# Second mixer of a two-block layer: blocks in another order, decay sums in two fp32r parts, causal tile pairs only, key products on VectorE

### Which function is being tuned?

```python
proj = h @ w_in                      # gq, gk, gv, gg, ga (16 wide), dq, dk, dv
log_a = log_sigmoid(ga @ w_alpha_up + b_alpha) / 16
# gated linear attention, per head: b = cumsum(log_a) along time
#   o_i = sum_{j<=i} (sum_d q_id k_jd exp(b_id - b_jd)) v_j
o_a = rmsnorm(gla(gq, gk, gv, log_a), gla_norm) * silu(gg)
# differential attention, causal, with a linear distance bias
o_b = (softmax(q1 k1 + bias) - lam * softmax(q2 k2 + bias)) @ dv
o = concat([o_a, rmsnorm(o_b, diff_norm) * (1 - lambda_init)])
return o @ w_o
```

### What does the change do?

1. Block order in the second mixer: gqk, gv0, gg0, gv1, gg1, dqk (4), dv (2), o2 (4). Linear-attention heads 0 to 2 go beside gg0, gv1, gg1, head 3 beside dv0, and the differential heads begin beside dv1. PSUM banks of side work and blocks change to suit.
2. The decay sums: log_a is split into `la_hi` and `la_lo` (fp32r) once, and the 0/1 matrices are copied to fp32r; two parts times 1024 columns per head and half. The eighth level's matrix of zeros goes; its place in the 1024 columns takes the sum for the cross term. The diagonal of the scores is a plain q times k.
3. The bias of the gate is a 17th row of the low-rank weights, against a row of ones, in place of a matmul of its own.
4. Scores of causal attention (first layer), retention and differential attention are computed for the three kept tile pairs of four; `dist` and `decay` are stored so.
5. The key products of linear attention move from GpSimd to VectorE; GpSimd's copies of log_a and q go (TensorE reads them in place). The sum over levels is three adds in place of a reduce.

The diff, cut to its core:

```diff
-                 ("gqk", 2), ("dqk", 4), ("gv", 2), ("gg", 2), ("dv", 2), ("o2", 4),
+                 ("gqk", 2), ("gv0", 1), ("gg0", 1), ("gv1", 1), ("gg1", 1), ("dqk", 4), ("dv", 2), ("o2", 4),
...
-                        mm = pe.matmul(ps[:, 5, t * SEQ:t * SEQ + SEQ], qst[:, t * P:t * P + P], tiles_a[:, bass.ds(8 + h, 1), :],
-                                       start=True, stop=True)
+                        mm = pe.matmul(ps[:, 5, t * P:t * P + (t + 1) * P], qst[:, t * P:t * P + P],
+                                       tiles_a[:, bass.ds(8 + h, 1), 0:(t + 1) * P], start=True, stop=True)
...
-                            mm = pe.matmul(ps[:, 4, jt * SEQ:jt * SEQ + SEQ], kst[:, d * SEQ + jt * P:d * SEQ + jt * P + P],
-                                           tiles_b[:, bass.ds(2 * h + d, 1), :], start=(d == 0), stop=(d == 1))
+                            mm = pe.matmul(ps[:, 4, jt * SEQ:SEQ + jt * P], kst[:, d * SEQ + jt * P:d * SEQ + jt * P + P],
+                                           tiles_b[:, bass.ds(2 * h + d, 1), jt * P:SEQ], start=(d == 0), stop=(d == 1))
...
             def low_rank(c):
 
-                if c == 0:
+                if c == 1:
                     pe.wait_ge(S("alpha_in"), 32)
-                    for t in range(NT):
-                        pe.matmul(ps[:, 6 + t, :], gaT[:, t * P:t * P + P], area_g[0:16, 0:512], start=True, stop=False)
-                        mm = pe.matmul(ps[:, 6 + t, :], ones[0:1, :], area_g[0:1, 512:1024], start=False, stop=True)
+                    pe.wait_ge(S("g_ga"), 1)
+                    for t in range(NT):
+                        mm = pe.matmul(ps[:, 6 + t, :], gaT[:, t * P:t * P + P], area_g[0:17, 0:512], start=True, stop=True)
                     mm.then_inc(S("g_z"), 1)
 
-            for n in range(2):
-                if n:
-                    pe.wait_ge(S("g_ga"), 1)
-                rows_block(base["gv"] + n, 1 - n, side=low_rank if n else nothing)
-
-
-            ke, qe = area_g[:, 0:LW], area_g[:, LW:2 * LW]
-            sT, cross, la_h = temp[:, 0:512], temp[:, 512:768], temp[:, 768:1024]
+            rows_block(base["gv0"], 1, side=low_rank)
...
             def linear_attention(c, h):
+                bank = gla_bank(h)
                 if c in (0, 4):
                     t = c // 4
-                    if t == 0:
-                        pe.wait_ge(S("g_la"), h + 1)
+                    if t == 0 and h == 0:
+                        pe.wait_ge(S("g_sums"), 1)
+                        pe.wait_ge(S("g_la"), 1)
                     else:
-                        pe.wait_ge(S("g_sT"), 3 * h + 1)
-                    la = la_h[:, t * P:t * P + P]
-                    for n in range(2):
-                        pe.matmul(ps[:, 4 + n, :], la, sums_m[:, n * 512:n * 512 + 512], start=True, stop=True)
-                    pe.matmul(ps[:, 6, 0:P], la, sums_m[:, LW + t * P:LW + t * P + P], start=True, stop=True)\
-                        .then_inc(S("g_sum"), 1)
+                        pe.wait_ge(S("g_sT"), 3 * h + t)
+                    at = slice(t * 512 + h * P, t * 512 + h * P + P)
+                    for la in (la_hi, la_lo):
+                        for n in range(2):
+                            cols = slice(n * 512 * (1 + t), n * 512 * (1 + t) + 512)
+                            mm = pe.matmul(ps[:, bank + n, :], la[:, at], sums_r[:, cols], start=(la is la_hi), stop=(la is la_lo))
+                    mm.then_inc(S("g_sum"), 1)
                 if c in (2, 6):
                     t = c // 4
+                    cs = slice(t * P, t * P + P)
                     pe.wait_ge(S("g_q"), 2 * h + t + 1)
-                    pe.wait_ge(S("g_k"), 2 * h + t + 1)
                     for n in range(LEVELS):
-                        mm = pe.matmul(ps[:, 4 + n // 4, n % 4 * P:n % 4 * P + P], ke[:, n * P:n * P + P],
-                                       qe[:, n * P:n * P + P], start=True, stop=True)
-                    mm.then_inc(S("g_score"), 1)
+                        pe.matmul(ps[:, bank + n // 4, n % 4 * P:n % 4 * P + P], ke[:, n * P:n * P + P],
+                                  qe[:, n * P:n * P + P], start=True, stop=True)
+                    pe.matmul(ps[:, bank + 1, 3 * P:4 * P], tiles_b[:, 4 + h, cs], tiles_b[:, h, cs], start=True, stop=True)\
+                        .then_inc(S("g_score"), 1)
                     if t == 1:
-                        pe.matmul(ps[:, 6, P:2 * P], cross[:, 0:P], cross[:, P:2 * P], start=True, stop=True)\
+                        pe.matmul(ps[:, bank + 2, P:2 * P], cross[:, 0:P], cross[:, P:2 * P], start=True, stop=True)\
                             .then_inc(S("g_cross"), 1)
             def linear_out(h):
 
+                bank = out_bank(h)
                 pe.wait_ge(S("g_sT"), 3 * h + 3)
+                if h:
+                    pe.wait_ge(S("rows5"), h)
                 v = [gv[:, jt, h * SEQ:(h + 1) * SEQ] for jt in range(NT)]
-                pe.matmul(ps[:, 7, 0:SEQ], sT[:, 0:P], v[0], start=True, stop=True)
-                pe.matmul(ps[:, 7, SEQ:], sT[:, P:SEQ], v[0], start=True, stop=False)
-                pe.matmul(ps[:, 7, SEQ:], sT[:, SEQ + P:], v[1], start=False, stop=True).then_inc(S("g_o"), 1)
-
-            pe.wait_ge(S("second_in"), 16)
-            for h in range(G_HEADS):
+                pe.matmul(ps[:, bank, 0:SEQ], sT[:, 0:P], v[0], start=True, stop=True)
+                pe.matmul(ps[:, bank, SEQ:], sT[:, P:SEQ], v[0], start=True, stop=False)
+                pe.matmul(ps[:, bank, SEQ:], sT[:, SEQ + P:], v[1], start=False, stop=True).then_inc(S("g_o"), 1)
+
+            for h, name in enumerate(gla_blocks):
                 def side(c):
                     if c == 0 and h:
                         linear_out(h - 1)
                     linear_attention(c, h)
-                    if h == G_HEADS - 1 and c in (5, 7):
-                        j = (c - 5) // 2
-                        turn_group(5, rows_d, j, 7, G_HEADS - 1, evicted=j)
-                rows_block(base["gg"] + h, 1 - h % 2, side=side)
-
-
-
-            q_h, diff, dT = temp[:, 512:1024], temp[:, 0:512], temp[:, 1024:1536]
+                rows_block(base[name], h % 2, side=side)
+
+            pe.wait_ge(S("g_sT"), 9)
+            pe.wait_ge(S("rows5"), 2)
+            with pe.Fori(0, 2) as i:
+                for k in range(2):
+                    cols_block(base["dqk"] + 2 * i + k, 1 - k)
...
             def diff_attention(pos):
-                if pos == 0:
-                    pe.wait_ge(S("turned5"), 2)
+                if pos == 1:
                     linear_out(G_HEADS - 1)
-                if pos == 2:
-                    turn_group(5, rows_d, 2, 6, 3, evicted=2)
-                if pos == 3:
-                    turn_group(5, rows_d, 3, 7, 4)
-                for h in at(pos, 4):
+                for h in at(pos, 6):
                     pe.wait_ge(S("d_p"), h + 1)
-                    pe.wait_ge(S("turned5"), max(3, 3 + h))
+                    pe.wait_ge(S("turned5"), 3)
                     for kt, t in ((0, 0), (0, 1), (1, 1)):
-                        mm = pe.transpose(ps[:, 6, kt * SEQ + t * P:kt * SEQ + t * P + P],
-                                          diff[:, t * SEQ + kt * P:t * SEQ + kt * P + P], ident)
+                        mm = pe.transpose(ps[:, 2, kt * SEQ + t * P:kt * SEQ + t * P + P],
+                                          diff[:, (t + kt) * P:(t + kt + 1) * P], ident)
                     mm.then_inc(S("d_turn"), 1)
-                for h in at(pos, 0):
-                    pe.wait_ge(S("d_q"), h + 1)
+                for h in at(pos, 2):
+                    if h:
+                        pe.wait_ge(S("turned5"), 4)
+                    else:
+                        pe.wait_ge(acc_freed, base["dv"] + 1)
                     for c in range(2):
                         for t in range(NT):
-                            mm = pe.matmul(ps[:, 4 + c, t * SEQ:t * SEQ + SEQ], q_h[:, c * SEQ + t * P:c * SEQ + t * P + P],
-                                           tiles_a[:, 8 + 2 * h + c, :], start=True, stop=True)
+                            mm = pe.matmul(ps[:, c, t * P:t * P + (t + 1) * P], tiles_a[:, 2 * h + c, t * P:t * P + P],
+                                           tiles_a[:, 8 + 2 * h + c, 0:(t + 1) * P], start=True, stop=True)
                     mm.then_inc(S("d_score"), 1)
+                if pos in (2, 3, 4):
+                    turn_group(5, rows_d, pos - 2, 2, pos - 1, evicted=pos - 2)
+                if pos == 5:
+                    pe.wait_ge(S("d_top"), 1)
+                    turn_group(5, rows_d, 3, 0, 4)
...
+            def last_gla(c):
+                if c == 1:
+                    pe.wait_ge(acc_freed, base["dv"] + 1)
+                    linear_out(G_HEADS - 2)
+                linear_attention(c - 1, G_HEADS - 1)
+
+            rows_block(base["dv"], 2, side=last_gla)
+            rows_block(base["dv"] + 1, 3, side=diff_attention)
...
```

(203 more changed lines are left out.)

178 lines of the change are left out of this document (91 added, 87 removed).

### What did one profiled run look like?

The page is one execution under the profiler, slowest core; times in us unless marked ns, Lnnn a source line. Parts: engine busy times, 40 slices in busy tenths (PEclk is TensorE's granted clock), DMA queues, the critical chain, the costliest instruction groups (busy, mean ns, idle before and its releaser), DMA issues.

```text
span 2656.9 us, 37345 instructions
## 1 busy us (share of the span) xinstructions
PE 2613.7 (98%) x13344; PEld 2301.9 (87%) x13344; DVE 1601.9 (60%) x1640; ACT 1306.6 (49%) x1545; POOL 85.1 (3%) x61
## 2 busy tenths in 40 slices
PE   8999999999999999999999999998999999999998
PEld 7988888888888888888888889887789999998887
DVE  5558755556655554544555665587677777776555
ACT  5445655554445444444444454554655544444444
POOL 0000000000000000000000000121000000000000
PEclk9999999999999999999999999999999999999999
DMA  7665665676666666667666666543456666666664
GB/s 243 199 199 167 183 186 169 186 211 225 198 197 191 198 198 198 200 196 202 195 201 204 195 190 190 166 134 121 153 180 203 200 199 197 202 201 203 202 203 157
DMA packets 233286, 507.67 MB, mean 191 GB/s; under 512 B 15829, under 2 KB 18229, under 8 KB 232436
## 3 DMA queue, kind: packets, MB, share of 16 engines
q1 hardware_dynamic: 231712, 499.31, 62.1%
q0 software_dynamic: 1360, 7.21, 0.8%
q10 hardware_dynamic: 132, 0.03, 0.0%
HBM read 504.39 MB, written 2.10 MB: 191 GB/s over the span
## 4 chain that ended last, share of the span: by engine, by line
PE 95%; DVE 3%; ACT 2%; issue 0%; DVEq 0%; ACTq 0%
PE ps L372 21%; PE ps L373 21%; PE ps L374 21%; PE ps L361 18%; PE ps L362 9%; DVE wlo L1317 1%; PE ps L439 1%; ACT whi L853 1%; PE ps L734 0%; PE ps L742 0%; PE ps L675 0%; DVE temp L1750 0%; ACT hT L900 0%; PE ps L507 0%; PE ps L796 0%
## 5 line engine op out<-in xcount | busy, mean ns | idle before, releaser
L1317 DVE TENSOR_TENSOR wlo<-raw,whi 128x1024 fp32r<-128x1024 f32 x944 | 1172.8, 1246 | 982.2 <-ACT whi L853 974.7
L853 ACT ACTIVATE whi<-raw 128x1024 fp32r<-128x1024 f32 x944 | 997.3, 1058 | 1273.9 <-PE ps L374 894.5
L361 PE MATMUL ps<-hT,whi 128*128 128x512 f32 x2304 | 757.9, 383 | 6.2 <-DVE wlo L1317 4.1
L372 PE MATMUL ps<-whi,hT 128*128 128x512 f32 x1792 | 696.2, 388 | 5.9 <-ACT big L958 2.4
L373 PE MATMUL ps<-wlo,hT 128*128 128x512 f32 x1792 | 681.9, 381 | 0.0
L374 PE MATMUL ps<-whi,hT 128*128 128x512 f32 x1792 | 681.5, 380 | 0.0
L362 PE MATMUL ps<-hT,wlo 128*128 128x256 f32 x2304 | 628.1, 273 | 0.0
L361 PEld LDWEIGHTS ps<-hT,whi 128*128 128x128 f32 x2304 | 435.5, 189 | 68.5 <-issue 4.7
L362 PEld LDWEIGHTS ps<-hT,wlo 128*128 128x128 f32 x2304 | 442.9, 192 | 0.1
L372 PEld LDWEIGHTS ps<-whi,hT 128*128 128x128 f32 x1792 | 340.6, 190 | 56.2 <-issue 3.4
L373 PEld LDWEIGHTS ps<-wlo,hT 128*128 128x128 f32 x1792 | 340.9, 190 | 48.6 <-issue 2.6
(11 more groups left out here) (246 smaller groups left out, 1079.3 us busy)
## 6 DMA issues: line engine op xcount, KB each, us to landing
raw<-w_ffn_in SPq DMA_DIRECT2D x352, 512.0 KB, 3.7
raw<-w_in SPq DMA_DIRECT2D x304, 512.0 KB, 4.2
raw<-w_ffn_out SPq DMA_DIRECT2D x176, 512.0 KB, 4.5
raw<-w_o_ret SPq DMA_DIRECT2D x32, 512.0 KB, 4.7
raw<-w_out SPq DMA_DIRECT2D x32, 512.0 KB, 4.7
raw<-w_o SPq DMA_DIRECT2D x32, 512.0 KB, 3.6
raw<-w_o_attn SPq DMA_DIRECT2D x16, 512.0 KB, 3.7
resid<-x SPq DMA_DIRECT2D x8, 256.0 KB, 5.9
```

The costliest lines, as they stand in the source:

```text
L361: pe.matmul(acc, whi[:, c % SLOTS, f], in_turn(hT[:, kt, :, :]), start=(kt == 0), stop=False)
L372: pe.matmul(acc, hi, w_hi, start=start, stop=False)
L853: act.activation(whi[:, c % SLOTS, :], raw[:, c % SLOTS, :], ACT.Copy).then_inc(hi_ready, 1)
L1317: dve.tensor_tensor(wlo[:, c % SLOTS, :], raw[:, c % SLOTS, :], whi[:, c % SLOTS, :].bitcast(F32), ALU.subtract).then_inc(lo_ready, 1)
```

### What were the times without the change?

| | |
|---|---|
| median of 3 runs | 2659.38 us (2658.95 to 2660.38) |
| span of the profiled execution | 2656.9 us |
| PE busy | 2613.7 us (98%) |
| PE weight loads busy | 2301.9 us (87%) |
| DVE (VectorE) busy | 1601.9 us (60%) |
| ACT (ScalarE) busy | 1306.6 us (49%) |
| POOL (GpSimd) busy | 85.1 us (3%) |
| HBM read | 504.39 MB, 191 GB/s over the span |
| chain that ended last, by engine | PE 95%; DVE 3%; ACT 2% |
| POOL key product, 128x1024, x8 | 3326 ns each |
| DVE query product, 128x1024, x8 | 1226 ns each |
| DVE cross product, 128x128, x8 | 2462 ns each |
| DVE reduce 128x1024 to 128x128, x8 | 1961 ns each |

### What happened to the run time?

The edit saved 0.93% of the run time.

The changed kernel took 2634.16 us (median of 4 runs, 2633.88 to 2634.47). The kernel before took 2659.16 us on the same chip. The ratio is 0.9907, with a 95% interval of 0.9895 to 0.9918: 25.0 us less.

What follows compares the result with a forecast made beforehand. TensorE was taken to bound the kernel, with 95% of the span on its path. From 2659.4 us, 15.4 us of its work and 7 us of waiting go and 3 us of new waits come: 2640 us, range 2630 to 2651.

Steps and rivals of the forecast that it cites:

- TensorE sets the end: Whole kernel: 95% of the span lies on TensorE's path; other engines' time counts only through waits of TensorE.
- The sizes of the terms of TensorE's work: Matmul work leaving TensorE: decay sums 8.5 us, dropped causal score pieces 5.2 us, bias matmuls 1.7 us; together 15.4 us.
- The wait at the first transposes goes, 7 us with its clock: Last linear-attention head meeting mixed rows' first transposes: moved into second dv block, 7 of 8 to 9 us should go.
- Waits and clock, net 4 us (7 us gained, 3 us of new waits): Second mixer: 7 us gained at the first transposes, clock included, less 3 us for waits the new order makes.
- the three new waits that were priced at 3 us: Low-rank gate needed one block earlier, dqk blocks waiting for third head, second dv chunk for last dqk eviction; 3 us.
- The chain to the level scores does not grow with the key products on VectorE: Linear attention: key products add about 1.1 us of VectorE per half, but its cross product beside GpSimd should shrink.

### Why was the prediction right, and where it was not?

The main cause of the 25.0 us is work that TensorE no longer does: with all of it put back (decay sums in fp32 with their 128 extra columns, a one-row bias matmul, the fourth tile pair of all causal scores) and everything else of the change kept, the kernel took 2649.3 us in place of 2634.2, so this work is worth 15.1 us. The second cause is what is left when that work is back and the key products are on GpSimd again: 2650.3 us were measured against 2660.0 for the kernel before, 9.8 us. What is left is the block order with its banks, three adds in place of a reduce, and less side work on the other engines (kept tile pairs only, products of 896 in place of 1024 columns, no copies on GpSimd). How the 9.8 us divide between the order and the lighter side work was not tested. Part of it is also chance of the clock: between the two profiled executions 1.7 us lie in the va blocks of the first layer, whose code is the same and where only the execution of the kernel before fell to half clock.

- *TensorE sets the end.* Right. It made 95% of the chain in both profiles, and work put back on it showed as 15.1 us, or 14.6 us by the ratios to the kernel before on each chip, of the 15.4 us that its start-to-start times gave. The Trainium skill, in "TensorE: Matmul & The Clock Gate" (Wait — 56ns, not 53.3ns?), has 215.7 ns between back-to-back matmuls of 512 columns at full clock; this trace agrees with 0.216 us. The Trainium skill, in "FP8 and Floating Point Precision" (TensorE Precision Notes), says that true fp32 takes four passes; 0.86 us against 0.216 us agrees.
- *The sizes of the terms of TensorE's work.* Nearly right. A decay-sum step fell from 1.94 to 0.92 us, 1.02 us in place of 1.07. The first attention's blocks lost 1.7 us and retention's 1.7 us, as 8 x 0.215 us each said. The sums alone, back in fp32, cost only 4.4 us of the 6.9 expected; of 6.3 us by the measured steps the blocks showed 5.5.
- *The wait at the first transposes goes, 7 us with its clock.* This is the step that failed. It began with a reading of the old trace: of the 6.8 us for which TensorE stood in the 26 us there, only 4.39 us were the wait at the first transposes, and 2.4 us were a wait of the first weight matmul of o2; of the 7.0 us of all transposes 2.6 us stood in the third o2 block. The wait at the first transposes is 4.58 us now and was 4.39 us; the releaser alone changed, from the gating of the rows to an eviction that stands behind 4.6 us of other work in VectorE's order. The half clock at the same place was not gone either: 6.8 us in the profiled execution, 3.4 us before, and 3.4 us again behind the same wait with the key products on GpSimd. When the eviction was put first, two waits of together 3.5 us stood three chunks on, and the kernel took 2633.7 us, 0.5 us less, which its executions (2631.3 to 2635.3 us) don't tell from nothing. When in the kernel before the gating came one chunk earlier, the dv block gained 5.6 us, the next gave back 4.6 (3.0 us of waiting gone, 1.7 us lost again to a further stretch of half clock), and 2657.1 us were measured beside 2659.3. Taking the sum of a wait and its clock as what its removal brings was wrong both times.
- *Waits and clock, net 4 us (7 us gained, 3 us of new waits).* Too small. The kernel with TensorE's work and GpSimd's key products put back, which keeps the new order, was 9.8 us faster than the one before. Its profile has 4.0 us less idle time in the mixer (422.23 - 408.61 = 13.6 us against 17.7) and two stretches of 3.4 us at half clock in place of four, about 3.1 us by the time that TensorE worked in them. That is 7.1 of the 8.6 us between the two profiled executions; the other 1.5 us are not attributed. Of the three new waits that were priced at 3 us, the changed kernel's profile shows one, 1.7 us ahead of the dqk blocks. In the changed kernel the waits that went are those beside o2: TensorE's waits in those four blocks were 10.7 us and are 5.0 us. The last scores and transposes now lie six chunks earlier, ahead of the need of o2's second half; that this is what ended three waits of 3.8 us in its first block is argued from the program order, and no run tested it alone.
- *The chain to the level scores does not grow with the key products on VectorE.* Right, and more than that. It shrank: VectorE's 128x128 cross product fell from 2.46 to 0.28 us. But the prediction gave this no price. With the keys alone back on GpSimd the kernel took 2638.3 us, 4.1 us more; with the fp32 sums back as well the keys cost only 1.0 us. By the four blocks with linear attention beside them it is 3.2 and 1.5 us. In the first such step the shorter sums had used up the slack in which GpSimd's product used to hide: TensorE waited 0.66 us there with the short sums and not at all with the long ones.

The error of 5.8 us (2640 forecast, 2634.2 measured) is thus the term of waits and clock, mis-sized: 4 us were forecast, 9.8 us measured, and in the main at another place than the one named. That the total came out within 6 us owes something to luck, as the wait that was to bring 7 us is still there.

### What carries over to other kernels?

Where one engine sets the end, price its work by start-to-start times and count it one for one; that held within 1 us in 15. A wait is another thing: before counting it as gain, follow the engine that ends it and ask whether it has less to do or is only asked at another time, since moving side work by one chunk gave 0.5 and 2.1 us, neither clear of noise, where 6 to 8 were hoped for. And after shortening the bounding engine's work, look again at chains that ran in its shadow: the same move of the key products was worth 1.0 us with the long sums and 4.1 us with the short ones.

### What did the runs show of the hardware?

- The granted clock has a share in the differences between executions of one kernel. The kernel before took 2656.8 to 2657.3 us in executions with a mean granted clock of 0.997, and 2662.2 to 2662.3 us in those with 0.994. In the profiled ones TensorE, while it had work, was at half clock in single stretches of 3.4 or 6.8 us. Two of them began within 0.6 us of the end of a wait of 1.7 or 4.4 us, in the changed kernel the long one began 1.3 us before a wait of 4.58 us ended. The one at 195 us followed a wait of 1.7 us and is missing in the changed kernel, which has the same wait: so the same code fell into half clock in one execution and not in another.
- A stretch at 1683 us followed no recorded wait, but the gate's matmuls, among them those with one row of weights (L713, 1*128). Such a stretch came in the same step in both kernels that had the one-row matmul put back (1579 and 1580 us), in none of the four profiles without it, and not in the kernel before with the gating one chunk earlier, which has it. What makes it was not tested.
- VectorE beside GpSimd: a multiply of 128x128 elements took 284 ns alone, 1232 ns on average beside GpSimd's product of 896 columns, and 2462 ns beside its product of 1024 columns in the kernel before. In the first such step of the changed kernel with the key products put back on GpSimd, GpSimd's product ran from 1596.23 to 1599.21 us, and the cross product, started at 1597.19 us, ended at 1599.37 us. The Trainium skill, in "SBUF — State Buffer" (Who interferes with whom), calls the port pair shared by the two an exclusive lock, so that one waits for the other's end; this step agrees.
